# Fourth quad of three down phases made of eight plain products, with a new home for the T1 differences and norm steps dealt anew

**Trace summary.** The page is one execution under the profiler, slowest core; times in us unless marked ns, Lnnn a source line. Parts: engine busy times, 40 slices in busy tenths (PEclk is TensorE's granted clock), DMA queues, the critical chain, the costliest instruction groups (busy, mean ns, idle before and its releaser), DMA issues.

```text
span 1186.0 us, 20110 instructions; the slowest of 8 cores (1180.4 to 1186.0 us)
## 1 busy us (share of the span) xinstructions
PE 1125.2 (95%) x6200; PEld 525.7 (44%) x6200; DVE 853.9 (72%) x1433; ACT 574.8 (48%) x986; POOL 166.4 (14%) x278
## 2 busy tenths in 40 slices
PE   3699999999999998999999999999999999999996
PEld 0244444444444443444454444444444444444445
DVE  3377777797676779685488867577787987788636
ACT  5244145645434447686656445443244545524423
POOL 3012000001101000141345322000000000001100
PEclk9699999999999999999999999999999999999999
DMA  9999998338996982010512373084184328437804
GB/s 222 163 136 165 197 166 172 72 91 186 167 165 101 162 178 50 15 27 18 101 28 60 94 141 73 2 145 86 36 137 86 63 41 141 86 90 146 156 1 143
DMA packets 39415, 127.82 MB, mean 108 GB/s; under 512 B 3984, under 2 KB 10640, under 8 KB 31248
## 3 DMA queue, kind: packets, MB, share of 16 engines
q0 software_dynamic: 26496, 100.90, 50.9%
q1 hardware_dynamic: 12816, 25.63, 6.5%
HBM read 208.54 MB, written 14.68 MB: 188 GB/s over the span
## 4 chain that ended last, share of the span: by engine, by line
PE 80%; DVE 7%; DMA 5%; issue 4%; ACT 2%; POOL 1%; DVEq 0%; ACTq 0%; POOLq 0%
PE ps L271 79%; DMA sb_arena<-w_ada 5%; DVE sb_arena L771 4%; DVE sb_arena L768 3%; ACT sb_arena L584 1%; ACT ps L584 1%; POOL sb_arena L1055 1%; PE ps L463 0%; DVEq L230 0%; ACT L584 0%; POOL sb_arena L1147 0%; ACTq L230 0%; DVE sb_modT L771 0%; DVE sb_der L768 0%; DVEq L2011 0%
## 5 line engine op out<-in xcount | busy, mean ns | idle before, releaser
L271 PE MATMUL ps<-sb_arena 128*128 128x512 bf16 (+3 forms) x5392 | 1077.5, 362 | 29.5 <-DVE sb_arena L768 9.5
L271 PEld LDWEIGHTS ps<-sb_arena 128*128 128x128 bf16 (+1 forms) x5392 | 488.6, 98 | 596.5 <-issue 69.5
L771 DVE TENSOR_TENSOR sb_arena<-sb_arena 128x1024 bf16<-128x1024 bf16 (+5 forms) x582 | 327.6, 592 | 57.6 <-ACT sb_arena L584 37.0
L584 ACT ACTIVATE sb_arena<-ps 128x512 f32<-128x512 f32 (+1 forms) x383 | 220.5, 598 | 171.9 <-PE ps L271 165.6
L584 ACT ACTIVATE ps<-ps 128x512 f32<-128x512 f32 x228 | 131.9, 580 | 252.7 <-PE ps L271 205.7
L768 DVE SCALAR_TENSOR_TENSOR sb_arena<-ps,sb_der,sb_arena 128x512 f32<-128x512 f32 (+1 forms) x192 | 138.5, 725 | 56.2 <-PE ps L271 44.9
L771 DVE TENSOR_TENSOR ps<-ps,sb_arena 128x512 f32<-128x512 f32 x172 | 119.9, 699 | 79.4 <-ACT ps L584 44.9
L771 DVE TENSOR_TENSOR sb_arena<-sb_arena,ps 128x512 bf16<-128x512 f32 (+1 forms) x192 | 131.1, 683 | 50.1 <-PE ps L271 42.4
L584 ACT ACTIVATE sb_arena<-sb_arena 128x512 bf16<-128x512 f32 (+4 forms) x193 | 120.9, 658 | 76.8 <-DVE sb_arena L768 55.2
L1055 POOL DMA_DIRECT2D sb_arena<-w_ffn x56 | 30.2, 545 | 550.9 <-PE ps L271 550.5
L584 ACT ACTIVATE sb_arena<-sb_arena,sb_modT,sb_der 128x512 bf16<-128x512 f32 x64 | 51.6, 812 | 58.6 <-DVE sb_arena L771 32.9
(11 more groups left out here) (48 smaller groups left out, 220.1 us busy)
## 6 DMA issues: line engine op xcount, KB each, us to landing
sb_arena<-w_ffn POOLq DMA_DIRECT2D x44, 1024.0 KB, 11.8
sb_arena<-w_ada POOLq DMA_DIRECT2D x36, 512.0 KB, 21.5
sb_arena<-w2q_ffn POOLq DMA_DIRECT2D x16, 640.0 KB, 16.1
sb_arena<-w2q_ffn POOLq DMA_DIRECT2D x12, 768.0 KB, 14.3
sb_arena<-xspill SPq DMA_DIRECT2D x6, 1024.0 KB, 11.3
y<-sb_arena SPq DMA_DIRECT2D x24, 256.0 KB, 3.8
sb_arena<-x POOLq DMA_DIRECT2D x4, 1024.0 KB, 12.6
sb_arena<-x SPq DMA_DIRECT2D x4, 1024.0 KB, 15.1
```

The costliest lines, as they stand in the source:

```text
L271: return self.h.matmul(out, lhsT, rhs, start=start, stop=stop, skip_group_check=onto)
L584: return self.h.activation(out=out, in_=in_, func=func, **kw)
L771: return self.h.tensor_tensor(out=out, in0=in0, in1=in1, op=op)
```

**Timings so far.**

| what | value |
|---|---|
| time before, median of 3 runs | 1185.36 us (1185.3 to 1185.93) |
| the profiled execution: its own time / span of its slowest core | 1187.61 us / 1186.0 us |
| spans of the eight cores | 1180.4 to 1186.0 us |
| busy: PE / DVE / ACT / POOL | 1125.2 / 853.9 / 574.8 / 166.4 us |
| DVE busy in the stretches 228:272, 439:486, 922:968 (the three down phases) | 40.21 of 44, 38.78 of 47, 42.50 of 46 us |
| gaps of PE shown from 232 to 272 us | 1.05, 0.92, 0.93, 0.33, 0.94 us |
| gaps of PE shown from 448 to 475 us | 0.92, 1.17, 0.93 us |
| gaps of PE shown from 927 to 967 us | 1.47, 0.93, 0.92, 0.33, 0.95 us |

**Reference program.**

```python
def rmsnorm(x, g):
    y = xf * lax.rsqrt(jnp.mean(xf * xf, axis=-1, keepdims=True) + EPS)
    return (y * g.astype(jnp.float32)).astype(x.dtype)

def swiglu(h, w1, w3, w2):
    return (jax.nn.silu(h @ w1) * (h @ w3)) @ w2

def block(x, mods, ...):                       # D_MODEL 1024, D_FF 2816, EPS 1e-6
    h = rmsnorm(x, norm_ffn1) * (1.0 + m(1)) + m(0)
    x = x + 0.5 * m(2) * swiglu(h, w1_ffn1, w3_ffn1, w2_ffn1)
    h = rmsnorm(x, norm_mix) * (1.0 + m(4)) + m(3)
    mix, s_f, s_b = mixer(h, w_in, ...)        # bidirectional GLA and a short gated convolution
    x = x + m(5) * mix
    h = rmsnorm(x, norm_ffn2) * (1.0 + m(7)) + m(6)
    x = x + 0.5 * m(8) * swiglu(h, w1_ffn2, w3_ffn2, w2_ffn2)
    return x, s_f, s_b
```

**Modification.**

- In the three down phases in which `slow` is None, quad 3 is made by `plain2`: four outputs, each the sum of two products of `n` = 6 matmuls with the weights and gated tokens as they are, and one eviction per output. No S sums, no T differences and no copies for that quad.
- `T1` used to overwrite the gated part 12. It now goes to `g_t1`: for the pairs of `ph` 1 to four places of the normalised tokens that no product reads directly, and to the last 2 KB of the two tiles of sums.
- `tick` steps: before, one at the start of such a phase and one beside every eviction. After, one at the start, one beside the products 2, 7, 3, 4, and one beside 6 from quad 1 on; then 2, 2, 3, 3 beside the four plain outputs. The four sums for the next up phase are dealt one to each plain output.
- In the next half's norm the second block's steps come in the order 4, 5, 6, 7, 0, 1, 2, 3.

```diff
+    def g_t1(self, mp, l, i, s):
+        if i < N_PAIRS[0]:
+            return self.gt(mp.g + i * G_TILE, "T1")
+        e = i - N_PAIRS[0]
+        return self.hw(e, 1) if e < 4 else self.bf(s[e - 4] + 6 * KB, 512)
...
+    def plain2(self, d, a, t):                                  # TensorE
+        b = {(0, 0): 2, (1, 0): 0, (0, 1): 4, (1, 1): 2}[a, t] + d.q % 2
+        self.wait_ge(("w2q",) + d[:4])
+        self.bank(b, ("evp", d[:4], a, t))
+        parts = [(A, g) for A, g in zip((("A11", "A12"), ("A21", "A22"))[a], ((11, 21), (12, 22))[t])]
+        for i in range(d.n):
+            for e, (A, g) in enumerate(parts):
...
+                ins = self.mm(c.ps[:, b, :], c.w2q(d, A)[:, i, :], c.gt(d.mp.g + i * G_TILE, g), i == 0 and e == 0, i == d.n - 1 and e == 1)
+        self.then_inc(ins, "pe_down", ("plain2", d[:4], a, t))
...
-            ins = self.tt(g("T1"), g(12), g(11), ALU.subtract)
+            ins = self.tt(c.g_t1(p.mp, p.l, p.i, p.st), g(12), g(11), ALU.subtract)
...
+    def plain2(self, d, a, t):                                  # VectorE
+        self.wait_ge(("plain2", d[:4], a, t), self.x_at[(dd, blk)], ("der", 8 if d.l else 2))
+        self.then_inc(self.stt(c.xv(dd, blk), c.ps[:, b, :], c.dcol(GCOL[d.l] + dd), c.xv(dd, blk)), "dve_x", ("evp", d[:4], a, t))
...
-        for kc in range(8):
-            for blk in t:
-                nid = nids[blk]
+        for e, kcs in ((0, range(8)), (1, (4, 5, 6, 7, 0, 1, 2, 3))):
+            blk, nid = t[e], nids[t[e]]
+            for kc in kcs:
...
     def beside(self, d, j):
-        if self.slow is None:
+        if self.slow is not None:
+            self.steps(self.slow.get((d.q, j), ()))
+        elif j in (2, 7, 3, 4) or j == 6 and d.q:
             self.tick(1)
-        else:
-            self.steps(self.slow.get((d.q, j), ()))
...
+        plain = 3 if self.slow is None else 4
         for q in range(4):
-            d, e = qs[q], qs[q + 1] if q < 3 else None
+            d, e = qs[q], qs[q + 1] if q + 1 < plain else None
...
+            if q < plain:
+                self.quad_steps(qs, d, e, q, end)               # the seven products, as before
+            else:
+                self.quad_plain(d, q, end)
...
-        self.y_by = [("ev", qs[2][:4], 4), ("ev", qs[3][:4], 4)]
+        self.y_by = [("ev", d[:4], 4) if d.q < plain else ("evp", d[:4], 1, 0) for d in qs[2:]]
...
+    def quad_plain(self, d, q, end):
+        if q == 3 and not end:
+            u.warm_silu()
+        for a, t in ((0, 0), (1, 0), (0, 1), (1, 1)):
+            dd, blk = 2 * d.q + a, d.t[t]
+            u.plain2(d, a, t)
+            u.x_at[(dd, blk)] = ("evp", d[:4], a, t)
+            if blk in self.last_squares:
+                u.square(self.last_squares[blk], blk, dd, ("prod", self.last_up, 4, 1))
+            self.tick(2 + t)
+            self.sum(1)
```

More of the change, by code:

```diff
@@ L38 @@
 G_OF = {"B11": 11, "B21": 21, "B12": 12, "B22": 22}
-Pair = namedtuple("Pair", "l hf i raw s g mp t")
-Quad = namedtuple("Quad", "l hf ph q n raw s mp t")
+Pair = namedtuple("Pair", "l hf i raw s g mp t st")
+Quad = namedtuple("Quad", "l hf ph q n raw s mp t st")
 Map = namedtuple("Map", "raw s g sil s5 w")
@@ L258 @@
     load_w13 = load_w2q = prod = prod2 = copy_x = copy_s5 = silu = add_v = add_x = gate = g_sum = s_sum = s2_sum = t_sum = skip
-    copy_d = evict_d = load_w2t = down_plain = skip
+    copy_d = evict_d = load_w2t = down_plain = plain2 = skip
     down_half = square_half = stats_half = root_half = final_half = skip
@@ L403, in prod2 @@
                 self.wait_ge(("gT", k, b) if b[0] == "T" else ("gate", k, G_OF[b]))
-            ins = self.mm(c.ps[:, o, :], w[:, i, :], c.gt(d.mp.g + i * G_TILE, b if b[0] == "T" else G_OF[b]), j in (1, 5) and i == 0, i == d.n - 1, j not in (1, 5))
+            r = c.g_t1(d.mp, d.l, i0 + i, d.st) if b == "T1" else c.gt(d.mp.g + i * G_TILE, b if b[0] == "T" else G_OF[b])
+            ins = self.mm(c.ps[:, o, :], w[:, i, :], r, j in (1, 5) and i == 0, i == d.n - 1, j not in (1, 5))
         self.then_inc(ins, "pe_down", ("prod2", key, j))
+    def plain2(self, d, a, t):
+        c = self.chip
+        b = {(0, 0): 2, (1, 0): 0, (0, 1): 4, (1, 1): 2}[a, t] + d.q % 2
+        self.wait_ge(("w2q",) + d[:4])
+        self.bank(b, ("evp", d[:4], a, t))
+        parts = [(A, g) for A, g in zip((("A11", "A12"), ("A21", "A22"))[a], ((11, 21), (12, 22))[t])]
+        i0 = N_PAIRS[0] * d.ph
+        for i in range(d.n):
+            for e, (A, g) in enumerate(parts):
+                if i == 0 or i == d.n - 1:
+                    self.wait_ge(("gate", (d.l, d.hf, i0 + (d.n - 1 if i else d.n - 2)), g))
+                ins = self.mm(c.ps[:, b, :], c.w2q(d, A)[:, i, :], c.gt(d.mp.g + i * G_TILE, g), i == 0 and e == 0, i == d.n - 1 and e == 1)
+        self.then_inc(ins, "pe_down", ("plain2", d[:4], a, t))
     def down_plain(self, l, hf, d, blk, t, w2, b):
@@ L921, in g_sum @@
             self.wait_ge(("gT", key, "T3"), ("gate", key, 11))
-            ins = self.tt(g("T1"), g(12), g(11), ALU.subtract)
+            ins = self.tt(c.g_t1(p.mp, p.l, p.i, p.st), g(12), g(11), ALU.subtract)
         elif j == 2:
             self.wait_ge(("gT", key, "T1"), ("gate", key, 22))
-            ins = self.tt(g("T2"), g(22), g("T1"), ALU.subtract)
+            ins = self.tt(g("T2"), g(22), c.g_t1(p.mp, p.l, p.i, p.st), ALU.subtract)
         else:
@@ L1372, in ffn1 @@
         tile = MAP1.g + 5 * G_TILE
-        c0, c1 = self.half_squares(4, 0, 7, tile, ("prod2", (0, 0, 1, 3), 4)), self.half_squares(5, 1, 7, tile, ("stats", 4))
+        c0, c1 = self.half_squares(4, 0, 7, tile, self.left_by[3]), self.half_squares(5, 1, 7, tile, ("stats", 4))
         a = self.panels((5, 6, 7, 8), [4 * i * KB for i in range(4)], 4, {i: ("spill", 0) for i in range(4)}, {8: 0})
@@ L1399, in ffn1 @@
         u.load_at(O_WV, 4096, u.chip.wv_d, ("wv",), ("spill", 0), ("tmp", 4, 3))
-        self.tmp_by = {i: ("h", 5, 7) for i in range(4)}
+        self.tmp_by = {i: ("h", 5, 3) for i in range(4)}
         self.in_ring = True
@@ L1403, in ffn1 @@
             nid = self.last_of[blk]
-            self.later(blk, self.norm_steps(nid, blk, self.modulate(GMM, 3, gmm, ("prod", last, 4, 1), True), True, False, ("tmp", 5, 7), None))
+            self.later(blk, self.norm_steps(nid, blk, self.modulate(GMM, 3, gmm, ("prod", last, 4, 1), True), True, False, ("tmp", 5, 3), None))
         self.wide = True
@@ L1691, in ffn2 @@
         u.rs[fin[0]], u.rs[fin[1]] = spare, 198 * KB
-        a, b = self.half_squares(fin[0], 2, 6, spare, ("prod2", (1, 0, 1, 3), 4)), self.half_squares(fin[1], 3, 7, spare, ("stats", fin[0]))
+        a, b = self.half_squares(fin[0], 2, 6, spare, self.left_by[3]), self.half_squares(fin[1], 3, 7, spare, ("stats", fin[0]))
         self.pace = [self.of(a, 0, 1), self.of(a, 1, 1), ((a,), (a, b)), self.of(b, 1, 1), self.of(b, 1, 1)]
@@ L1723, in strassen @@
         self.mp, self.raws, self.sums = mp, list(mp.raw), list(mp.s)
+        self.st = None
         self.sfree, self.g_by = {}, {}
         self.sil_by, self.s5_by = [None, None], [None, None]
-        self.slow, self.pace = {}, [((), ())] * 6
+        self.slow, self.pace, self.left_by = {}, [((), ())] * 6, {}
         self.w2_tail, self.last_squares, self.last_of = None, {}, {}
     def up_of(self, l, hf, ph, i, t):
-        return Pair(l, hf, i + N_PAIRS[0] * ph, self.raws[i % 3], self.sums[i % 2], self.mp.g + i * G_TILE, self.mp, t)
+        return Pair(l, hf, i + N_PAIRS[0] * ph, self.raws[i % 3], self.sums[i % 2], self.mp.g + i * G_TILE, self.mp, t, self.st)
     def quad_of(self, l, hf, ph, q, t):
@@ L1734, in quad_of @@
         raw = (w[0], w[1], self.raws[(n - 3) % 3], w[0] if ph else self.mp.g + 5 * G_TILE + 2 * KB)[q]
-        return Quad(l, hf, ph, q, n, raw, self.sums[(n - 2 + q) % 2], self.mp, t)
+        return Quad(l, hf, ph, q, n, raw, self.sums[(n - 2 + q) % 2], self.mp, t, self.st)
     def t_sums(self, l, hf, t, before):
@@ L1751, in next_half @@
         yield True
-        for kc in range(8):
-            for blk in t:
-                nid = nids[blk]
+        freed = ("prod", last, 4, 1), ("prod2", last[:2] + (1, 1), 5)
+        for e, kcs in ((0, range(8)), (1, (4, 5, 6, 7, 0, 1, 2, 3))):
+            blk, nid = t[e], nids[t[e]]
+            for kc in kcs:
                 s = self.sils % 2
                 self.sils += 1
-                u.apply(nid, blk, kc, self.mp.sil + s * 2 * KB, gm, sh, mod(kc), True, self.sil_by[s], ("prod", last, 4, 1))
+                u.apply(nid, blk, kc, self.mp.sil + s * 2 * KB, gm, sh, mod(kc), True, self.sil_by[s], freed[e == 1 and kc < 4])
                 self.sil_by[s] = u.h_at[(kc, blk)] = ("h", nid, kc)
                 yield True
-        self.s5_by = [("tmp", nids[t[1]], 7)] * 2
+        self.s5_by = [("tmp", nids[t[1]], 3)] * 2
         if sums:
@@ L1788, in up_phase @@
         u, n = self.u, N_PAIRS[ph]
+        self.st = (self.sums[n % 2], self.sums[(n - 1) % 2])
```

(63 more changed lines are left out.)

**Estimate beforehand.** VectorE was taken to set the pace in the three down phases, busy 9.47 of 10 us. -11.8 + 4.5 + 3.8 = -3.5 us, slightly more if gaps merge, gave 1181.4 us, 8 in 10 between 1177.6 and 1185.0.

**Outcome.** Run time stayed within half a per cent, down by 0.18%.

Over the first series of runs the changed kernel takes 1184.34 us (median) against 1186.22 us for the kernel before, a ratio of 0.9982 (95% interval 0.9975 to 0.9988). Measured a second time, beside the last experiments, the whole change has a ratio of 0.9992 (0.9982 to 1.0001). The medians are over all executions, the ratios over those in which no die of four cores was slowed by a lower clock. So it is a gain of 1 to 2 us, half or less of the 4 us that were forecast; the time is that of the slowest of eight cores, which differ by 5 us within one execution, so what follows measures stretches of the program on every core.

A forecast was written before the change was run, and what follows sets the result against it.

The forecast's parts named there:

- The rival that the forecast named: Plain quad's load makes its end and the next phase's T differences 2 to 3 us late: about 1188 us; slower, chance 0.08.
- 3.8 us of matmuls added: Down phases: eight products instead of seven add 6 matmuls per phase, 1.3 us each phase, 3.8 us in all on TensorE's path.
- 11.8 us of gaps to be won: TensorE's gaps in the three down phases, 4.2, about 3.0 and about 4.6 us: the most that could be won.
- about 1.5 us of gaps a phase that stay: Idle time of TensorE expected to remain in each down phase, entering the sum as 4.5 us.
- Slightly more if gaps merge: Remark on the sum for the down phases: the gain could slightly exceed 3.5 us; no separate size given.
- the gain comes from VectorE work taken out of the last quad: Quad 3: two evictions (0.74 us) and four sums (0.55 us) removed, near 3.7 us of VectorE per phase, and two bank copies.
- 0.5 us at each of quads 0 and 1: Down phases: these quads keep their sums and lose about one norm step each, so 0.5 us of gap stays at each.
- 0.6 us at the start of the next up phase: The plain quad's last eviction is late, so the next phase's second product, taking its bank, waits some 0.6 us.
- the exchange between copy, eviction and product: Inside quad 3: claimed as removed, a plain quad waiting for VectorE only at its fourth output; no separate size given.
- The first gap: First down phase's 1.05 us gap: claimed to go, as product 6's eviction no longer stands behind a norm step awaiting the roots.

**Why the forecast was right in the phases and wrong in the sum.**

The forecast was 1181.4 us, 4 us less than before. The measured gain is 1 to 2 us (ratio 0.9982, and 0.9992 when measured again).

**The main cause.** The three down phases gave what was forecast, and the mixer behind the second of them took most of it back. On the median core the stretches around the three phases fell from 52.54 to 50.82, from 67.55 to 66.90 and from 221.89 to 220.73 us, 3.53 us in sum; the mixer rose from 209.47 to 211.70 us, and 0.20 us went in an up phase. The sum is -1.1 us. Of the mixer's 2.23 us, 0.67 is two waits that grew and about 1.6 is TensorE's clock: after a wait of 2.05 us for GpSimd (1.77 before) the granted clock fell to its lower level on 14 of 16 cores, and 41 matmuls took 8.0 us instead of 6.4. With that wait filled by eight matmuls that nobody needs, no core lost the clock, the mixer took 210.14 us, and the kernel was 1.4 us faster than the whole change measured beside it.

**The step that failed** is the last one of the forecast: it took the sum over the three phases, -3.5 us, for the change of the whole kernel. The rest of the kernel, whose instructions are the same before and after, stood in that sum at nothing, without a reason given. The runs show +2.23 us in the mixer and +0.20 us in an up phase instead. The rival that the forecast named, gaps that move on into the next up phase, came to those 0.20 us only.

**Why untouched code became slower.** The change leaves out 39 recorded instructions of VectorE and 10 of ScalarE, so all that comes behind them has another number in its engine's stream. Pauses of 0.15 to 0.5 us in which VectorE or ScalarE has nothing left to wait for stand, all 520 of them in the eight traces, ahead of an instruction whose number, counted from 0, is 59 more than a multiple of 128. In the mixer such a pause left a masked product of VectorE, in all seven traces of changed kernels; GpSimd then came ahead of VectorE's next work and held it up by 0.82 us, and TensorE waited 0.39 us longer. In the three traces with the whole change, and in none of the four with a part of it, one came to stand inside a root on ScalarE, on every core, and the wait for GpSimd grew by 0.28 us.

**The sum over the phases: 3.8 us of matmuls added, 11.8 us of gaps to be won, about 1.5 us of gaps a phase that stay.** It gave -3.5 us, and the phases measured -3.53. In part that is luck, since its errors cancel. The gaps that stayed are 1.62, 1.70 and 2.17 us, 1.0 us more than forecast, and a wait in the up phase ahead of the third down phase grew by 0.28 us. Against that, a gap of 0.56 us on the border to the mixer, which the forecast left out, went as well, and six gaps fewer saved about 0.16 us each beyond what the timeline lists for them, 1.0 us by estimate.

**"Slightly more if gaps merge."** This remark made 3.5 into 4.0 without a row behind it. The 0.16 us per gap are such a term, but the longer gaps that stayed used it up.

**That the gain comes from VectorE work taken out of the last quad** is only half right. With the fourth quad made of eight plain products but the norm steps dealt as before, the first phase took 53.25 us, 0.71 longer than before. With the new deal of norm steps and seven products as before it took 52.75, 0.21 longer. Together they took 1.72 us off. The deal keeps the norm steps away from quads 0 to 2, so evictions are in time there, and the plain quad, which TensorE runs through without waiting for VectorE until its fourth output, is where the steps can go. Without it they delayed the last evictions (gaps of 1.48, 0.67 and 2.46 us). In the second phase, which no up phase follows, the deal needed no plain quad: alone it took off 0.93 us, and the whole change 0.65.

**Where the gaps stay.** The forecast left 0.5 us at each of quads 0 and 1 and 0.6 us at the start of the next up phase. The last is there with 0.62 us in the first phase and 0.61 in the third. In quads 0 and 1 of the first phase none is left. Instead there are 1.00 us (1.23 in the third phase) before the last product of quad 2: it needs a bank copy by ScalarE, and before the change products of quad 3 lay between. The forecast had counted what the exchange between copy, eviction and product costs in the last quad as removed; it moved to the quad before.

**The first gap.** It went as forecast: 1.05 us to none in the first phase, 1.47 to 0.33 in the third. The new deal does it, which puts no norm step beside product 6 of the first quad: with the deal alone the gap is gone too, and with the plain quad alone it stays at 1.05 us.

**What stays open.** What VectorE and ScalarE do in a pause at one of those numbers, and why most instructions with such a number show none. Why 0.20 us more is waited in the up phase behind the first down phase was not followed. And 1.77 us of waiting cost the clock on 5 of 40 cores and 2.05 us on 14 of 16: that no core lost the clock with the wait filled shows that it falls behind that idle stretch, but not what decides on a single core.

**What to carry to other kernels.**

When a stage is bound by one engine, moving that engine's optional work and giving it a place to go can be one change: try them together, since each alone can lose, and stage by stage, since where nothing follows at once the move alone can be the better. In this kernel a Strassen quad hides its copies behind the next quad's products, so the last one before any other work shows them bare. And after a gain upstream, compare the untouched stages too, stretch by stretch and on every core, and number the instructions where an engine stands without a reason: a wait that grows by 0.3 us can cost 1.6 us of clock behind it, and a handful of matmuls without use can be cheaper than idling.

**What was not expected of the hardware.**

A wait of TensorE of 1.77 us was followed by the lower clock on 5 of 40 cores and one of 2.05 us on 14 of 16, with the same work around it. Filled down to 0.33 us, it was followed by it on none of 8. These are counts from eight executions, not a rule. In the kernel with the new deal alone three cores lost the clock in the first down phase too, where waits of 1.48, 0.67 and 2.46 us follow each other; their stretch took 54.3 to 54.4 us instead of 52.7.

Taking instructions out of one phase moved pauses in others. All 520 pauses of 0.15 to 0.5 us with nothing left to wait for, on VectorE and ScalarE in eight traces of eight cores, stand ahead of an instruction whose number in its engine's stream is 59 more than a multiple of 128. The two in the mixer stood ahead of the same instruction on all eight cores.
